# A hybrid attention block on eight cores: a third PSUM bank for latents, residual rows in buffers of their own, and a share of the turned blocks copied by ScalarE

## The edit

The latents use three banks; the rotary rows and the cosine rows share one bank, and the cosine rows are turned four blocks at a time. Of every four turned blocks ScalarE copies one. The first two sets of weights of the MLA branch are issued when the last projection is done, ahead of the last gatings. Thirteen of the 16 residual blocks get buffers in `uT` and are all loaded after the last branch step. The last sum of squares is made in halves, the scaling in halves, and the addition is split between GpSimd and VectorE.

```diff
+CS_TURNS = (5, 7, 12, 16)
-    XR = [view(OGAf, 20480 + i * 4096, [128, D], F32) for i in range(3)]
+    XR = [view(OGAf, 20480 + i * 4096, [128, D], F32) for i in range(3)] + [view(uT_flat, i * 4096, [128, D], F32) for i in range(13)]
+    LB = [PJP[:, 0, :], PJP[:, 1, :], ST[0][:, 1, :]]
+    def turned(blk):
+        return act_done if blk % 4 == 1 else dve_done, ("ut", blk)
 ...
     def tensor_latent(blk):
-        qt.wait_ge(dve_done, ("ut", blk))
-        if blk >= 2:
-            qt.wait_ge(dve_done, ("lat", blk - 2))
-            qt.wait_ge(act_done, ("ks", blk - 2))
+        qt.wait_ge(*turned(blk))
+        if blk >= 3:
+            qt.wait_ge(dve_done, ("lat", blk - 3))
+            qt.wait_ge(act_done, ("ks", blk - 3))
 ...
     def scalar_preamble():
+            if 0 <= i - 2 < NB and (i - 2) % 4 == 1:
+                blk = i - 2
+                qa.wait_ge(pe_done, ("ut", blk))
+                scalar_copy(uT[:, :, blk * 128:(blk + 1) * 128], ST[blk % 2][:, 0, :]..., ("ut", blk))
 ...
     def vector_preamble(sz):
-            if 0 <= i - 2 < NB:
+            if 0 <= i - 2 < NB and (i - 2) % 4 != 1:
 ...
-            if 5 <= i < 21:
-                vector_copy(CSN[:, k * 128:(k + 1) * 128], ST[1][:, 1, 0:128], ("cs", k))
+            if i - 1 in CS_TURNS:
+                vector_copy(CSN[:, k * 512:(k + 1) * 512], ST[1][:, 1, :], ("cs", k))
 ...
     def scalar_output():
+            if m == 15:
+                for hh, event in enumerate(("half mix", ("mix", 15))):
+                    qa.wait_ge(pe_done, event)
+                    ae.activation(out=sqj2[:, hh * 512:(hh + 1) * 512], in_=YO[3][:, hh, :], func=AF.Square, accum_out=...)
 ...
     def vector_output():
-                ve.scalar_tensor_tensor(out=RES[g]..., in0=YO[m % 4][:, :, :], ...).then_inc(*dve_done.up(("res", m)))
+                for hh in range(2):
+                    ve.scalar_tensor_tensor(out=RES[g][:, half], in0=YO[m % 4][:, hh, :], ...)
+                qv.wait_ge(dve_done, ("res", m))
+                qv.wait_ge(xr_in[m], m)
+                ve.tensor_tensor(out=RES[g][:, 512:1024], in0=RES[g][:, 512:1024], in1=XR[m][:, 512:1024], op=ALU.add).then_inc(*dve_done.up(("out", m)))
 ...
     def pool_next_weights(p, turn):
+        elif not p.mla and used == max(proj_end[x, False, 7] for x in "kvqz"):
+            pool_branch_weights(0, 0)
+            pool_branch_weights(0, 1)
 ...
     def pool_branches():
-        pool_branch_weights(0, 0)
-        pool_branch_weights(0, 1)
 ...
     def pool_output():
-                qg.wait_ge(dve_done, ("res", m))
-                ge.tensor_tensor(out=RES[g][:, :], in0=RES[g][:, :], in1=XR[g][:, :], op=ALU.add).then_inc(*pool_done.up(("out", m)))
+                qg.wait_ge(dve_done, ("half res", m))
+                ge.tensor_tensor(out=RES[g][:, 0:512], in0=RES[g][:, 0:512], in1=XR[m][:, 0:512], op=ALU.add).then_inc(*pool_done.up(("out", m)))
 ...
     def sync_program():
-        for i in range(18):
-            if i < 16:
-                g = i % 3
-                if i >= 3:
-                    qs.wait_ge(pool_done, ("out", i - 3))
-                se.dma_start(out=XR[g][:, :], in_=xl_b[2 + 2 * i, :, :]).then_inc(*xr_in[g].up(i, 16))
-            if i >= 2:
-                m = i - 2
-                qs.wait_ge(pool_done, ("out", m))
-                se.dma_start(out=outd_b[m, :, :], in_=RES[m % 3][:, :]).then_inc(*out_done[m % 3].up(m, 16))
+        for m in range(3):
+            load_residual(m)
+        qs.wait_ge(pe_done, ("branch", 63))
+        for m in range(3, 16):
+            load_residual(m)
+        for m in range(16):
+            qs.wait_ge(dve_done, ("out", m))
+            qs.wait_ge(pool_done, ("out", m))
+            se.dma_start(out=outd_b[m, :, :], in_=RES[m % 3][:, :]).then_inc(*out_done[m % 3].up(m, 16))
```

More of the change, by code:

```diff
@@ L359, in build_program @@
     gpost_b = view(OGAf, 16384, [128, D], F32)
-    XR = [view(OGAf, 20480 + i * 4096, [128, D], F32) for i in range(3)]
+    uT_flat = uT[:, :, :].rearrange("p c t -> p (c t)")
+    XR = [view(OGAf, 20480 + i * 4096, [128, D], F32) for i in range(3)] + [view(uT_flat, i * 4096, [128, D], F32) for i in range(13)]
     RES = [view(ARENA, at, [128, D], F32) for at in (32768, 36864, 43008)]
@@ L397, in build_program @@
     gpost_in = signal("gpost_in")
-    xr_in = [signal("xr_in%d" % i) for i in range(3)]
+    xr_in = [signal("xr_in%d" % i) for i in range(16)]
     out_done = [signal("out_done%d" % i) for i in range(3)]
@@ L458, in tensor_preamble @@
         qt.wait_ge(consts_made, "all")
-        freed.update({0: (dve_done, ("lat", NB - 1)), 1: (dve_done, ("lat", NB - 2)), 2: (dve_done, ("ut", NB - 1)), 3: (dve_done, ("ut", NB - 2))})
+        freed.update({0: (dve_done, ("lat", NB - 3)), 1: (dve_done, ("lat", NB - 2)), 2: (dve_done, ("ut", NB - 1)), 3: (dve_done, ("ut", NB - 2))})
         for i in range(NB + 10):
@@ L468, in tensor_preamble @@
                 if blk >= 2:
-                    qt.wait_ge(dve_done, ("ut", blk - 2))
+                    qt.wait_ge(*turned(blk - 2))
                 pjv = ST[blk % 2][:, 0, :].bitcast(BF16).rearrange("p (c t) -> p c t", c=8)
@@ L490, in tensor_preamble @@
                         qt.wait_ge(dve_done, ("kpe", k - 1))
+                    qt.wait_ge(dve_done, ("cs", sum(turn < i for turn in CS_TURNS) - 1))
                     for j in range(nb):
-                        t = te.transpose(out=ST[0][0:32, 1, :].bitcast(BF16)[:, j * 128:(j + 1) * 128], in_=KPR[k % 2][:, j, :], identity=ident_bf[:, :])
+                        t = te.transpose(out=ST[1][0:32, 1, :].bitcast(BF16)[:, j * 128:(j + 1) * 128], in_=KPR[k % 2][:, j, :], identity=ident_bf[:, :])
                     t.then_inc(*pe_done.up(("kpe", k)))
-            if 4 <= i < 20:
-                k = i - 4
+            if i in CS_TURNS:
+                k = CS_TURNS.index(i)
                 qt.wait_ge(act_done, ("table", 1))
@@ L498, in tensor_preamble @@
                     qt.wait_ge(dve_done, ("cs", k - 1))
-                te.transpose(out=ST[1][:, 1, 0:128], in_=CSO[:, k, :], identity=ident_f[:, :]).then_inc(*pe_done.up(("cs", k)))
+                runs = [n for n, (b0, nb) in enumerate(KPE_RUNS) if b0 + nb + 5 < i]
+                if runs:
+                    qt.wait_ge(dve_done, ("kpe", runs[-1]))
+                for j in range(4):
+                    t = te.transpose(out=ST[1][:, 1, j * 128:(j + 1) * 128], in_=CSO[:, 4 * k + j, :], identity=ident_f[:, :])
+                t.then_inc(*pe_done.up(("cs", k)))
     def tensor_latent(blk):
-        pj = blk % 2
         qt.wait_ge(wl_in, "all")
-        qt.wait_ge(dve_done, ("ut", blk))
-        if blk >= 2:
-            qt.wait_ge(dve_done, ("lat", blk - 2))
-            qt.wait_ge(act_done, ("ks", blk - 2))
+        qt.wait_ge(*turned(blk))
+        if blk >= 3:
+            qt.wait_ge(dve_done, ("lat", blk - 3))
+            qt.wait_ge(act_done, ("ks", blk - 3))
         first = 0 if own(blk) else 256
         for c in range(8):
-            t = te.matmul(PJX[pj][:, first:432], lhsT=uT[:, c, blk * 128:(blk + 1) * 128], rhs=WL[:, c, first:432], start=(c == 0), stop=(c == 7))
+            t = te.matmul(LB[blk % 3][:, first:432], lhsT=uT[:, c, blk * 128:(blk + 1) * 128], rhs=WL[:, c, first:432], start=(c == 0), stop=(c == 7))
         t.then_inc(*pe_done.up(("lat", blk)))
@@ L657, in tensor_output @@
                     t = te.matmul(YO[g][:, hh, :], lhsT=MT[:, c, m * 128:(m + 1) * 128], rhs=WO[:, c, hh * 512:(hh + 1) * 512], start=(c == 0), stop=(c == 7))
+                if m == 15 and hh == 0:
+                    t.then_inc(*pe_done.up("half mix"))
             t.then_inc(*pe_done.up(("mix", m)))
@@ L695, in scalar_preamble @@
                 ae.activation(out=sqj, in_=xs[i % 5], func=AF.Square, accum_out=stat[:, i * 8:i * 8 + 1]).then_inc(*act_done.up(("sq", i)))
+            if 0 <= i - 2 < NB and (i - 2) % 4 == 1:
+                blk = i - 2
+                qa.wait_ge(pe_done, ("ut", blk))
+                scalar_copy(uT[:, :, blk * 128:(blk + 1) * 128], ST[blk % 2][:, 0, :].bitcast(BF16).rearrange("p (c t) -> p c t", c=8), ("ut", blk))
             if 0 <= i - 4 < NB:
@@ L698, in scalar_preamble @@
                 s0 = blk * 8 + 3
-                L = PJX[blk % 2]
+                L = LB[blk % 3]
                 qa.wait_ge(pe_done, ("lat", blk))
@@ L749, in scalar_output @@
         for m in range(16):
-            qa.wait_ge(pe_done, ("mix", m))
             if m:
                 qa.wait_ge(act_done, ("osq", m - 1))
+            if m == 15:
+                for hh, event in enumerate(("half mix", ("mix", 15))):
+                    qa.wait_ge(pe_done, event)
+                    ae.activation(out=sqj2[:, hh * 512:(hh + 1) * 512], in_=YO[3][:, hh, :], func=AF.Square,
+                                  accum_out=stat[:, 15 * 8 + 4 * hh:15 * 8 + 4 * hh + 1]).then_inc(*act_done.up(("osq", 15) if hh else "half osq"))
+                continue
```

(29 more changed lines are left out.)

## The program it belongs to

```python
u = rmsnorm(h, pre_norm_g)                       # h: 16 meta rows, then 4096 rows of x, 1024 wide
cq, ckv, k_pe_raw, z_mla, fq, fk, fv, f_logit, z_fox, gate_a, gate_b = split(u @ w_in)
q = rmsnorm(cq, ...) @ w_uq;  kv = rmsnorm(ckv, ...) @ w_ukv      # latents, 16 heads
k_pe = rope(k_pe_raw, pos)
o_mla = causal_block_attention(q_m, k_m, v_mla, MLA_SCALE)
y_mla = (o_mla * silu(z_mla)) @ w_br_mla
cum = cumsum(log_sigmoid(f_logit + b))           # forget gate
o_fox = causal_block_attention(fq, fk, fv, FOX_SCALE, cum)
y_fox = (o_fox * silu(z_fox)) @ w_br_fox
mixed = (sigmoid(gate_a) * y_mla + sigmoid(gate_b) * y_fox) @ w_out
h = h + rmsnorm(mixed, post_norm_g)              # output: h without the meta rows
```

## The kernel as it stood

| what | before |
|---|---|
| time, median of 3 runs | 2048.54 us |
| profiled execution: its own time; span of its slowest core | 2047.5 us; 2046.5 us |
| spans of the 8 cores | 2037.5 to 2046.5 us |
| PE, DVE, ACT, POOL busy | 92%, 46%, 66%, 18% |
| DMA moved, mean | 63.79 MB, 31 GB/s |

### Its profile

The page is one execution under the profiler, slowest core; times in us unless marked ns, Lnnn a source line. Parts: engine busy times, 40 slices in busy tenths (PEclk is TensorE's granted clock), DMA queues, the critical chain, the costliest instruction groups (busy, mean ns, idle before and its releaser), DMA issues.

```text
span 2046.5 us, 35124 instructions; the slowest of 8 cores (2037.5 to 2046.5 us)
## 1 busy us (share of the span) xinstructions
PE 1888.2 (92%) x11585; PEld 972.5 (48%) x11787; DVE 943.1 (46%) x1645; ACT 1344.1 (66%) x1825; POOL 368.5 (18%) x441
## 2 busy tenths in 40 slices
PE   4669899999999999999999999999999999799997
PEld 2434444444444444555555555555655554344443
DVE  7866556555646556343434433443434342122223
ACT  4647688888888888767676767677676768211122
POOL 5741010111101111001110101010101000102447
PEclk9979999999999999999999999999999999899999
DMA  6610010000000000001010101010000100325218
GB/s 190 178 46 10 4 23 1 10 1 10 4 8 10 1 11 1 12 3 22 3 22 3 22 3 22 3 17 8 7 16 9 16 3 1 58 35 98 40 28 288
DMA packets 26735, 63.79 MB, mean 31 GB/s; under 512 B 3584, under 2 KB 8000, under 8 KB 26496
## 3 DMA queue, kind: packets, MB, share of 16 engines
q0 software_dynamic: 14896, 23.43, 7.5%
q1 hardware_dynamic: 11664, 38.09, 5.9%
HBM read 74.65 MB, written 9.19 MB: 41 GB/s over the span
## 4 chain that ended last, share of the span: by engine, by line
PE 80%; ACT 7%; issue 5%; DVE 4%; DMA 2%; POOL 1%; ACTq 0%; DVEq 0%; SPq 0%; POOLq 0%
PE ST L577 23%; PE OP L594 20%; PE PJ L549 6%; PE PJ L544 6%; PE PJ L528 5%; ACT ARENA L735 4%; PE ST L640 3%; PE ST L642 3%; PE PJ L553 3%; ACT FLr L735 2%; DVE ARENA L765 1%; PE PJ L642 1%; PE OP L642 1%; PE OP L640 1%; PE PJ L510 1%
## 5 line engine op out<-in xcount | busy, mean ns | idle before, releaser
L735 ACT ACTIVATE ARENA<-ST 128x1024 bf16<-128x1024 f32 (+3 forms) x1056 | 897.7, 869 | 291.8 <-PE ST L577 186.4
L577 PE MATMUL ST<-ARENA 128*128 128x512 bf16 (+6 forms) x2098 | 568.0, 345 | 25.6 <-ACT ARENA L735 9.7
L765 DVE CAST ARENA<-PJ 64x512 bf16<-64x512 f32 (+3 forms) x594 | 326.1, 567 | 440.1 <-PE PJ L544 137.0
L594 PE MATMUL OP<-ARENA 128*128 128x512 bf16 (+3 forms) x1500 | 407.2, 343 | 3.8 <-DVE ARENA L765 0.2
L735 ACT ACTIVATE FLr<-ST 128x1024 bf16<-128x1024 f32 (+3 forms) x352 | 305.5, 868 | 95.9 <-PE ST L577 53.3
L577 PEld LDWEIGHTS ST<-ARENA 128*128 128x128 bf16 (+1 forms) x2112 | 181.0, 98 | 251.4 <-issue 129.2
L594 PEld LDWEIGHTS OP<-ARENA 128*128 128x128 bf16 x1584 | 144.8, 97 | 140.8 <-issue 0.7
L1122 POOL TENSOR_TENSOR OGBf<-TMP,ARENA 64x512 bf16<-64x512 f32 x64 | 73.7, 1151 | 679.3 <-DVE TMP L923 679.3
L1122 POOL TENSOR_TENSOR OGAf<-TMP,ARENA 64x512 bf16<-64x512 f32 x64 | 73.7, 1152 | 572.3 <-DVE TMP L923 571.0
L549 PE MATMUL PJ<-WBIG,uT 128*128 128x128 bf16 x2112 | 150.3, 219 | 0.5
L549 PEld LDWEIGHTS PJ<-WBIG,uT 128*128 128x128 bf16 x2112 | 133.3, 97 | 33.8 <-issue 1.8
(11 more groups left out here) (190 smaller groups left out, 1981.2 us busy)
## 6 DMA issues: line engine op xcount, KB each, us to landing
OGAf<-xl SPq DMA_DIRECT2D x37, 512.0 KB, 6.4
WBIG<-w_grp POOLq DMA_DIRECT2D x48, 256.0 KB, 3.7
out<-ARENA SPq DMA_DIRECT2D x16, 512.0 KB, 4.5
ARENA<-xl SPq DMA_DIRECT2D x12, 512.0 KB, 4.6
WBIG<-w_bra POOLq DMA_DIRECT2D x8, 256.0 KB, 4.1
TKreg<-w_brf POOLq DMA_DIRECT2D x8, 256.0 KB, 3.9
TKreg<-w_grp POOLq DMA_DIRECT2D x8, 256.0 KB, 4.7
OGAf<-w_out POOLq DMA_DIRECT2D x2, 1024.0 KB, 19.3
```

The lines of the kernel that those rows point to most:

```text
L577: t = te.matmul(ST[s][:, j, 0:n], lhsT=key_block(G, blk)[0:rows, :], rhs=QX[G.head][0:rows, G.M * 512 + off:(G.M + 1) * 512], start=True, ...
L594: t = te.matmul(OP[G.slot_o][:, off:512], lhsT=value_block(G, blk), rhs=PT[G.n % 4][:, j, 0:n], start=(G.first and j == 0), stop=(G.last a ...
L735: ae.activation(out=PT[it.n % 4][:, 0:ng, 0:it.width], in_=ST[it.n % 2][:, 0:ng, 0:it.width], func=AF.Exp, scale=float(MLA_SCALE if it.mla ...
L765: ve.tensor_copy(out=out, in_=in_).then_inc(*dve_done.up(*event))
```

## On the chip

The edit saved 0.74% of the run time.

The changed kernel takes 2032.28 to 2033.83 us, the kernel before beside it 2047.99 and 2048.54 us (executions in which one die ran at a lower clock are left out). The ratio is 0.9926, 95% interval 0.9897 to 0.9955: about 15 us faster, 0.7%. 2016 us had been predicted, with a range of 2007 to 2028.

The account below looks back on a forecast made before the run. TensorE was taken to bound the kernel for most of its span, its work unchanged; 12 us at the way into the branches, 13 at the end and 7 in the preamble sum to 32 us: 2016 us, range 2007 to 2028.

Parts of the forecast that it names:

- The end of the kernel: After the last mix: a tail of 24.9 us falls to 8 to 10 us; 13 us saved, the stall counted in.
- The stall of the eighth mix: Output blocks: 13 loads go ahead of every store; the fourth result holds the eighth mix up by 2 to 3 us.
- The slow case: In the tail: loads and stores at only 161 to 190 GB/s take some 90 us; kernel about 2052 us.
- The early weights: Between attention and branches: TensorE's 11.4 us wait goes, lower clock behind it gives 1 to 2 us; 12 us counted.
- The preamble: Before the first score: VectorE, busy about 85%, gives up 8 copies of 0.68 us and cosine copies; 7 us counted.

## Review

### Why the prediction was wrong

The main cause of the measured 15 us is the early issue of the first branch weights: alone it made the kernel 14.5 us faster (10.5 to 18.4), 12.6 us by the trace. The third latent bank adds 6 to 7 us (2039.5 us without it, 2033 with it), and the new order of loads and stores at the end takes 3 to 5 us back.

**The end of the kernel: the failed step.** It was reasoned that the last mix ends at 2021.6 us, which leaves a tail of 24.9 us to the end at 2046.5, of which 13 us could be saved. That time was read from the last TensorE row of the chain of waits. But a chain leaves an engine as soon as another one releases what comes next; the row was the twelfth of 16 mixes. The simple count would have shown it: 16 mixes of 3.45 us from 1980.0 end at 2035.2, and the timeline has the last one end at 2035.4. The real tail was 11.1 us on that core; from the start of the last matmul to the end it fell only from 10.8 to 10.3 us (medians of the cores). The 8.6 us residual load lay beside TensorE's work: it landed 0.6 us after the last mix, and only the additions after it, three of some 2.35 us, lay behind. This one term explains the miss: 13 us saved were forecast, and 4.3 us (2.0 to 6.6) were lost when this part was run alone.

**The tail is hardly shorter because VectorE's order holds it**, as the chain of waits has it. In the changed kernel the 15th block is scaled at 2022.98 us, only after the 16th block's sum of squares, though its own was done at 2019.1, and the 16th follows at 2025.67. Halving the last sum of squares does not shorten what then stands in that order; this is read from the trace and wasn't tried.

**The stall of the eighth mix** was forecast at 2 to 3 us: 13 residual loads of 0.52 MB go out ahead of the first store, the fourth result needs that store's buffer, and the eighth mix needs the PSUM bank that the fourth result frees. The mechanism was right: the store landed 26.1 us after the first mix began (25 had been forecast) and took 14.67 us, and TensorE waited 2.1 to 3.6 us on the eight cores. The slow case that was also named, loads and stores at 161 to 190 GB/s, did not come: DMA moved 289 GB/s between 1960 and 1985 us. What was left out is that the clock falls behind such a wait: the mix after it took 5.30 us instead of 3.45, at a granted clock of 0.68 of 2.4 GHz over that stretch, a mean of the two levels 1.2 and 2.4 GHz. The 16 mixes took 57.3 to 60.5 us on the cores, 55.0 before. With the loads issued between the stores, bytes unchanged, the stores landed in 4.5 us instead of 12.6, no mix waited, and the kernel took 2027.7 us, some 5 us less than the changed one. The Trainium skill ("DMA: Bandwidth & Descriptors", Queues, rings and completion order) says that each DMA engine consumes what one issuing engine queued in ring order; the trace agrees: the store landed 14.67 us after its issue and 1.3 us after the last of the 13 loads ahead of it.

**The early weights** (the first two sets of branch weights, issued when the last projection is done) were forecast at 12 us, the wait of 11.4 us and some of the lower clock behind it. That was right: with this part alone the way into the branches got 10.4 us shorter and the branches 2.2 us, 12.6 together. Before, the first 8 branch matmuls had run at a granted clock of 0.50, behind the wait.

**The preamble** was forecast at 7 us and got 5.8, but for the wrong reason, so that the number came near by luck. VectorE's busy share of about 85% was taken for the bound, and the gain was counted from the 8 copies of 0.68 us and the cosine copies that it gives up; the third bank was named only as an addition. With all copies back on VectorE the kernel took the same time (2033 us), though VectorE was then busy 88 instead of 83 us of the 100 from 30 to 130 us (core 4). With two latent banks and everything else of the change the first score came at 139.9 us, as before (138.6). It was the bank: in those 100 us TensorE stood 17.0 us ahead of the latents before, 8.8 of it until VectorE had read a bank out, and 0.0 with three. Not all of that is gained, since the transposes one step ahead then wait 22.9 us instead of 10.4. The Trainium skill ("Perfetto Trace Analysis", Optimization Strategy) says that the same gap repeating on the engine that should be saturated can mean too few buffers in SBUF or PSUM; the trace agrees, with 17.0 us of idle time ahead of the latents before and 0.0 after.

The preamble and the weights were thus right in sum (19 forecast, 18 measured); some 15 of the 17 us between forecast and result are the end's.

### What to carry to other kernels

Before a tail is priced, find the last instruction of the bounding engine in its timeline, and not in the chain of waits: what the chain shows after leaving an engine may run beside it. Prefetches that share a queue with stores belong between the stores and no further ahead than they are needed. An engine that is busy 85% may give up work without any gain in time; look at what the waiting engine's idle time ends on, and whether that is a buffer.

### What the runs showed that was not expected

- Halving an addition between two engines bought 1.1 us for a block: GpSimd's whole addition took 2.35 us, and after the change its half takes 1.27 us while VectorE's half takes 1.19. For the last block it is 3.8 us from the start of its scaling to the end of its addition before the change, and 2.8 after it.
- A wait of 3.45 us on TensorE cost another 1.85 us at the lower clock.
- Cores that run the same program differ by 8 us at the first score before the change (133.5 to 141.3 us) and by 3.3 us after it (131.6 to 134.9); with two banks the spread is back (136.7 to 142.8). What makes the cores differ wasn't tried.
